# Query pieces, scores and routes of the first two tiles at other batches in a PEER decoder step

## The chip, the cores and the metric

The kernel runs on one core of a Trainium2 chip. The metric is the time of the program on the device in microseconds (us), median of several executions. A core has a TensorE (PE in the profile) for matrix products, a VectorE (DVE), a ScalarE (ACT), a GpSimd (POOL) and a SyncE (SP); each runs its own queue of instructions in order and waits on semaphores. Sixteen DMA engines carry transfers that SP and POOL issue.

## The reference

One decoder layer for a prompt of 512 tokens and 8 samples of 8 tokens (64 rows), D = 1024, float32. The mixing half (mLSTM and dilated attention, merged through gates) comes first. The second half is a PEER expert retrieval, which fills most of the time:

```
q = (hb @ wq).reshape(blk, P_HEADS, P_QDIM)          # 8 heads, 256 wide
s1 = einsum('thd,nd->thn', q[..., :128], k1)         # 128 keys each
s2 = einsum('thd,nd->thn', q[..., 128:], k2)
v1, i1 = top_k(s1, 16); v2, i2 = top_k(s2, 16)
sc, pos = top_k(v1 + v2 over all 256 pairs, 16)      # 16 experts of 16384
eidx = take_along_axis(i1 * 128 + i2, pos)
g = softmax(sc)
act = gelu(einsum('td,thkd->thk', hb, u[eidx]))
out = einsum('thk,thkd->td', g * act, v[eidx])
```

## The kernel before

Tokens stand on the 128 partitions, in tiles 0 to 3 of the prompt and tile 4 of the samples. A **block** is one tile with one head (for tile 4, two heads on two halves of the partitions); there are 36, and BLOCKS lists their order: tile 0 with heads 0 to 3, tile 1 with heads 3 to 0, tiles 0 and 1 in turn with heads 4 to 7, then tiles 2 and 3, then tile 4. A block needs 16 **rows**: row n of the ring is one gather of 1 MB, an expert's u and v (2 x 1024 floats) for each of 128 tokens. Two rows make a **batch** g, so block b has batches 8b to 8b + 7.

For every batch, in each engine's own queue: POOL gathers two rows into ring slots (line 2064) once the slot's last user is done; DVE takes the dot product of u with the token's input (line 2468, `dots_of`); ACT makes gelu, weight and a diagonal of it (lines 2300, 2305, 2309, `diags`); PE multiplies that diagonal with v and adds it up in PSUM (line 2215), which frees the slots. The ring has 8 slots for rows 0 to 39, 10 from row 40 on and 12 later. From row 42 to the growth to 12, row n follows row n - 10 in its slot.

Before a block's rows can be gathered it is **routed**: PE computes the query in **pieces** (`query`, line 2081; one half of one head's query for tile 0, tile 1 or both, 8 steps over D from the weights `pr_wq`), ACT copies each piece out (`query_taken`, line 2254; a piece waits until the one before it is copied, as there is one bank), PE multiplies with the keys (`scores`, line 2092), ACT copies the scores (line 2271), DVE finds the 16 experts (`route`, lines 2422 to 2460), with one exponential on ACT in the middle (`route_exp`, line 2276). Pieces 4 to 17 and the scores and routes of blocks 2 to 15 have places by hand: piece_place, score_place, scored_place and route_place give the batch at which each stands in its engine's queue; piece n is copied two batches after its place. On PE a batch's sums come first, then scores, then a piece, then other work; on DVE and ACT the route and the copies come ahead of that batch's dots and diagonals.

The weights of a round (1 MB; a round is one head's two or four pieces) are loaded into one buffer, line 1776: SP issues them when the last piece of the round before is computed, and SP's queue walks through the batches in order, with the loads of the gate weights `side_unit` (lines 2011 and 2013) in between.

Other work stands at fixed batches in the same queues: units of the merge for tile 1 up to batch 6 (`unit1`, lines 2132 and 2139); tile 1's output product in four halves at batches 11 to 14 (`product`, line 2106); its squares on ACT at 16, mean on DVE at 17 (`product_mean`, line 2490), trunk at 18, input at 19, turned on PE at 19; from batch 14 on, for every three batches, a gate (line 2147) and a branch product (line 2156) of the other tiles, whose sigmoid is on ACT three batches later.

Of the kernel before, what the change touches and what calls it, by code (L numbers as in the profile page):

```python
# [1719 lines left out]
ALONE = 4  # L1720
# [9 lines left out]
TILE0, TILE1, BOTH, OTHERS = slice(0, P), slice(P, GROUPED), slice(0, GROUPED), slice(GROUPED, T)  # L1730
# [16 lines left out]
def piece_place(n):  # L1747


    r, h, half, span = PIECES[n]  # L1750
    if span == TILE0:
        return half + (3, 8)[h - 2]
    if span == TILE1:
        return half + (21, 25, 31, 38)[ALONE - 1 - h]
    if span == OTHERS and h == OTHER_HEADS[0]:
        return 117 + half
    slow = 2 * (h if span == BOTH else PH + OTHER_HEADS.index(h)) - 3
    return PER * slow + 4 + 2 * half

# [2 lines left out]
PER = TOPK // BATCH  # L1762
FIRST_LOOPED = 4
PIECE_AT = {piece_place(n): n for n in range(FIRST_LOOPED, len(PIECES))}


def taken_place(n):
    return piece_place(n) + 2
# [59 lines left out]
FIRST_ROUTE, ROUTE, SCORE, SCORED = 3, 6, 2, 4  # L1828
# [3 lines left out]
def score_place(b):  # L1832


    return {2: 7, 3: 12, 4: 24, 5: 28, 6: 36, 16: 120}.get(b, PER * (b - 2) + SCORE)


def scored_place(b):
    return {2: 9, 3: 14, 4: 26, 5: 30, 6: 38, 16: 122}.get(b, PER * (b - 2) + SCORED)


def route_place(b):
    return {2: 10, 3: 15, 4: 27, 5: 32, 6: 40, 16: 123}.get(b, PER * (b - 2) + ROUTE)


SCORE_AT = {score_place(b): b for b in range(2, len(BLOCKS))}
SCORED_AT = {scored_place(b): b for b in range(2, len(BLOCKS))}
ROUTE_AT = {route_place(b): b for b in range(2, len(BLOCKS))}


# [950 lines left out]
```

## Time and profile before

| | us |
|---|---|
| median of 3 executions | 2342.45 (2340.18 to 2342.76) |
| the profiled execution | 2351.81 |
| span of its instructions | 2350.0 |
| PE busy in it | 1761.5 (75%) |
| DVE busy in it | 1231.1 (52%) |
| ACT busy in it | 744.0 (32%) |
| POOL busy in it | 703.4 (30%) |

The profile is one execution, with times in us from the first instruction. It moved 887.28 MB at a mean of 378 GB/s. The stretch of the batches is 766 to 2330 us; batch 3 is summed at 795 us, batch 21 at 899. In a row of the timeline the columns are start, duration, engine, line, operation, output and inputs, count, and in brackets the idle time before it and what ended that.

### The profile page before, as it was taken

The numbers are of one execution on the slowest core, as the hardware profiler recorded it, in microseconds if no ns is written. First come the engines' busy times: TensorE is split into PE (matmuls) and PEld (weight loads), VectorE is DVE, ScalarE is ACT, GpSimd is POOL, SyncE is SP. The second block draws the span as 40 slices with busy tenths as digits, with TensorE's granted clock in tenths as the row PEclk, the third lists the DMA queues.
The fourth block names the chain that finished last, engine by engine and source line by source line (L and its number), as shares of the span: only waits on it lengthen the run. The fifth ranks groups of instructions, "written<-read, shape, count | busy, mean of one in ns | idle before, by whom it ended". The sixth has DMA issues, their size and how long they took to land.

```text
span 2350.0 us, 30070 instructions
## 1 busy us (share of the span) xinstructions
PE 1761.5 (75%) x11440; PEld 971.4 (41%) x11440; DVE 1231.1 (52%) x3173; ACT 744.0 (32%) x2204; POOL 703.4 (30%) x702
## 2 busy tenths in 40 slices
PE   7999999989998888888884655655656665654554
PEld 5777458867876544443441212211212221211111
DVE  2000011254333585676565775777676675767764
ACT  3000012322332353444333433433232232334422
POOL 0000101111020343334333444344434434343441
PEclk9999999998999989999997878787877876787787
DMA  9988868779978999999999999999999999999996
GB/s 394 346 331 323 341 233 320 266 270 359 364 281 311 419 364 420 419 419 420 419 418 376 398 412 398 386 419 419 420 420 419 419 413 414 396 420 419 421 420 278
DMA packets 128204, 887.28 MB, mean 378 GB/s; under 512 B 16016, under 2 KB 17328, under 8 KB 42044
## 3 DMA queue, kind: packets, MB, share of 16 engines
q0 software_dynamic: 85760, 691.32, 72.7%
q1 hardware_dynamic: 41348, 193.92, 21.5%
q8 instruction: 90, 1.47, 0.3%
q14 instruction: 54, 0.44, 0.0%
q10 hardware_dynamic: 952, 0.13, 0.0%
HBM read 872.96 MB, written 99.39 MB: 414 GB/s over the span
## 4 chain that ended last, share of the span: by engine, by line
DMA 31%; DVE 17%; PE 15%; issue 3%; ACT 3%; POOL 2%; ACTq 0%; POOLq 0%; DVEq 0%
DMA pr_ring<-in_uv,pr_idx 25%; PE ps L2215 8%; DVE pr_ring L2468 4%; DMA merged<-in_uv,pr_idx 4%; PE ps L2081 3%; POOL pr_ring L2064 1%; PE ps L2106 1%; ACT pr_coef L2305 1%; DVE pr_hot L2448 1%; DVE pr_hot L2452 1%; DVE pr_ind L2426 1%; DMA x_later<-in_x_prompt 1%; DMA trunk<-in_uv,pr_idx 1%; DVE pr_ind L2423 1%; DVE pr_pick L2455 1%
## 5 line engine op out<-in xcount | busy, mean ns | idle before, releaser
L2215 PE MATMUL ps<-pr_ring,pr_diag 64*64 64x512 f32 (+1 forms) x3836 | 612.4, 733 | 512.2 <-ACT pr_diag L2309 511.7
L2064 POOL DMA_INDIRECT pr_ring<-in_uv,pr_idx x504 | 548.8, 1089 | 952.7 <-PE ps L2215 816.7
L2215 PEld LDWEIGHTS ps<-pr_ring,pr_diag 64*64 64x64 f32 (+1 forms) x3836 | 152.2, 156 | 885.9 <-ACT pr_diag L2309 693.1
L2468 DVE CUSTOM_DVE_ANT_0 pr_ring<-pr_ring,h_later 128x1024 f32<-128x1024 f32 x270 | 325.5, 1227 | 208.6 <-DMA pr_ring<-in_uv,pr_idx 208.0
L2300 ACT ACTIVATE pr_gel<-pr_dots 128x2 f32<-128x2 f32 x288 | 58.3, 203 | 719.2 <-DVE pr_dots L2468 718.6
L2468 DVE CUSTOM_DVE_ANT_0 pr_ring<-pr_ring,h_first 128x1024 f32<-128x1024 f32 x119 | 142.9, 1225 | 110.0 <-DMA pr_ring<-in_uv,pr_idx 109.8
L2468 DVE CUSTOM_DVE_ANT_0 pr_ring<-pr_ring,h_second 128x1024 f32<-128x1024 f32 x115 | 138.4, 1225 | 83.6 <-DMA pr_ring<-in_uv,pr_idx 83.3
L2309 ACT ACTIVATE pr_diag<-fold,pr_coef 128x64 f32<-128x64 f32 x576 | 164.4, 332 | 0.0
L2081 PE MATMUL ps<-trunk,pr_wq 128*128 128x128 f32 (+2 forms) x640 | 148.5, 390 | 10.8 <-ACT trunk L2254 9.7
L2305 ACT ACTIVATE pr_coef<-pr_gel,pr_wgt 128x1 f32<-128x1 f32 x576 | 138.2, 287 | 27.9 <-ACT pr_gel L2300 1.7
L2081 PEld LDWEIGHTS ps<-trunk,pr_wq 128*128 128x128 f32 x640 | 111.3, 211 | 76.8 <-issue 43.6
L480 PE MATMUL ps<-trunk,ap_ring 128*128 128x288 f32 x384 | 127.1, 413 | 1.5 <-DVE trunk L328 1.5
L481 PE MATMUL ps<-trunk,ap_ring 128*128 128x288 f32 x384 | 125.3, 408 | 0.0
L451 POOL DMA_DIRECT2D out_win_s<-in_cache x54 | 26.4, 492 | 283.4 <-PE ps L481 209.5
L523 PE MATMUL ps<-ap_ring,trunk 128*128 128x512 f32 x192 | 83.5, 594 | 0.0
L2300 ACT ACT_TABLE_LOAD x64 | 82.1, 1283 | 1.2
L481 PEld LDWEIGHTS ps<-trunk,ap_ring 128*128 128x128 f32 x384 | 73.4, 191 | 20.4
L480 PEld LDWEIGHTS ps<-trunk,ap_ring 128*128 128x128 f32 x384 | 71.6, 191 | 23.9 <-issue 5.4
L2147 PE MATMUL ps<-trunk,side_unit 128*128 128x320 f32 x256 | 73.8, 442 | 0.0
L558 DVE COPY vS<-ps 64x512 f32<-64x512 f32 x3 | 2.1, 693 | 136.6 <-PE ps L512 136.6
L376 DVE TENSOR_TENSOR late_rows<-ps,late_bias 128x512 f32<-128x512 f32 x2 | 1.4, 692 | 135.0 <-PE ps L366 135.0
L2215 PE MATMUL ps<-merged,pr_diag 64*64 64x512 f32 (+1 forms) x396 | 70.6, 749 | 0.0
(365 smaller groups left out, 2427.5 us busy)
## 6 DMA issues: line engine op xcount, KB each, us to landing
out_win_s<-in_cache POOLq DMA_DIRECT2D x64, 1020.0 KB, 8.2
side_unit<-in_w_merge SPq DMA_DIRECT2D x36, 768.0 KB, 8.6
sa_ring<-in_cache SPq DMA_DIRECT2D x24, 1024.0 KB, 9.3
pr_wq<-in_peer_wq SPq DMA_DIRECT2D x18, 1024.0 KB
late_ring<-in_w_ada SPq DMA_DIRECT2D x8, 2048.0 KB, 15.8
sa_ring<-in_kcacheB SPq DMA_DIRECT2D x16, 1024.0 KB, 6.6
out_win_s<-in_cache POOLq DMA_DIRECT2D x16, 1008.0 KB, 8.3
ap_ring<-in_w_attn_qk SPq DMA_DIRECT2D x5, 2048.0 KB, 27.9
```

The source lines that it names most:

```text
L451: pool.dma_start(dst, src).then_inc(k.s_roll, 16)
L480: pe.matmul(ps[:, left, 0:TH], w[:, c, j * P:(j + 1) * P], hT[:, c, 0:TH], **on)
L481: return pe.matmul(ps[:, right, 0:TH], w[:, c, j * P:(j + 1) * P], hT[:, c, TH:T], **on)
L523: mm = pe.matmul(ps[0:tile_rows(j), u % 2, :], tokens, w[:, c, :], start=c == 0, stop=c == KD - 1)
L2064: pool.indirect_dma_start(row(n), None, d["uv"], bass.IndirectOffsetOnAxis(ap=idx[:, b % 4, j:j + 1], axis=0)).then_inc(arrived[slot(n)], 16)
L2081: mm = pe.matmul(ps[:, QUERY_BANK, 0:cols.stop - cols.start], e.wq[:, c, half * P:(half + 1) * P], e.h2T[:, c, cols], start=c == 0, stop=c ...
L2147: mm = pe.matmul(ps[:, SIDE_BANK, 0:REST], front.unit[:, u % 2, c, :], k.hT[:, c, rest_cols], start=c == 0, stop=c == KD - 1)
L2215: mm = pe.matmul(ps[half * TS:(half + 1) * TS, bank + t, :], diag[tokens, slot(n), :], row(n)[tokens, o:o + CHUNK], start=b == OPENING[i] ...
L2300: act.activation(gel[:, o:o + BATCH], dots[:, o:o + BATCH], ACT.Gelu).then_inc(s_gel, 1)
L2305: act.activation(coef[:, o + j:o + j + 1], gel[:, o + j:o + j + 1], ACT.Copy, scale=wgt[:, b % 4, at:at + 1]).then_inc(s_cf, 1)
L2309: act.activation(diag[:, o + j, :], k.fold[:], ACT.Copy, scale=coef[:, o + j:o + j + 1]).then_inc(s_dg, 1)
L2468: ins = dve.tensor_tensor_reduce(u, u, e.h2(BLOCKS[b][0]), 1.0, 0.0, ALU.mult, ALU.add, dots[:, slot(n):slot(n) + 1])
```

## The change

Places of batches alone are changed; no instruction is added or taken away. Pieces 6 and 7 (head 3 for tile 0) go from batches 8 and 9 to 10 and 11; pieces 10 to 15 (heads 2, 1, 0 for tile 1) each go three batches back, 25 to 28 up to 39 to 42; pieces 16 and 17 (head 4 for both tiles) from 44 and 46 to 48 and 50. The copies go with them. Scores, their copies and the routes of blocks 3, 5, 6, 7 and 8 follow. As SP issues the weights of a round at the batch of the last piece before it, those loads move too: for the rounds that start with pieces 12, 14, 16 and 18, from batches 26, 32, 39 and 46 to 29, 35, 42 and 50.

```diff
     if span == TILE0:
-        return half + (3, 8)[h - 2]
+        return half + (3, 10)[h - 2]
     if span == TILE1:
-        return half + (21, 25, 31, 38)[ALONE - 1 - h]
+        return half + (21, 28, 34, 41)[ALONE - 1 - h]
     if span == OTHERS and h == OTHER_HEADS[0]:
         return 117 + half
+    if span == BOTH and h == ALONE:
+        return 48 + 2 * half
...
 def score_place(b):
-    return {2: 7, 3: 12, 4: 24, 5: 28, 6: 36, 16: 120}.get(b, PER * (b - 2) + SCORE)
+    return {2: 7, 3: 14, 4: 24, 5: 31, 6: 37, 7: 45, 8: 53, 16: 120}.get(b, PER * (b - 2) + SCORE)
...
 def scored_place(b):
-    return {2: 9, 3: 14, 4: 26, 5: 30, 6: 38, 16: 122}.get(b, PER * (b - 2) + SCORED)
+    return {2: 9, 3: 16, 4: 26, 5: 33, 6: 39, 7: 47, 8: 55, 16: 122}.get(b, PER * (b - 2) + SCORED)
...
 def route_place(b):
-    return {2: 10, 3: 15, 4: 27, 5: 32, 6: 40, 16: 123}.get(b, PER * (b - 2) + ROUTE)
+    return {2: 10, 3: 17, 4: 27, 5: 34, 6: 41, 7: 48, 8: 56, 16: 123}.get(b, PER * (b - 2) + ROUTE)
```

By the old rule, blocks 7 and 8 had scores at 42 and 50, copies at 44 and 52, routes at 46 and 54. The change gives piece by piece, as before and after: lead of the weights' issue to the piece that needs them, in batches, 4, 3, 5, 6, 5 and 6, 6, 5, 6, 6 for the rounds that start with pieces 6, 10, 12, 14 and 16, and 14 and 10 for piece 18.

## Rows read from the trace of the kernel before

**Rows 1.** The page: what the DMA engines moved, in 40 equal slices

```profile
GB/s 394 346 331 323 341 233 320 266 270 359 364 281 311 419 364 420 419 419 420 419 418 376 398 412 398 386 419 419 420 420 419 419 413 414 396 420 419 421 420 278
```

**Rows 2.** The windows view by stage, with its line of columns

```profile
core 0: us, PE busy (x) PEld busy (x) DVE busy (x) ACT busy (x) POOL busy (x), PEclk, DMA share, GB/s
...
840.00:880.00 40.00, 39.94 (x191) 16.29 (x192) 31.53 (x80) 21.31 (x57) 18.65 (x16) 0.93 0.91 338
880.00:1230.00 350.00, 300.55 (x1669) 158.41 (x1669) 220.43 (x544) 142.93 (x408) 134.68 (x121) 0.93 1.01 419
```

**Rows 3.** The chain that ended last, in order: start, duration, what

```profile
836.58 1.23 DVE pr_ring L2468
...
840.06 6.45 PE ps L2215 x32
...
879.74 16.76 DMA pr_ring<-in_uv,pr_idx
```

**Rows 4.** Timeline of PE: pieces 6 and 7

```profile
825.27 2.05 PE L2081 MATMUL ps<-trunk,pr_wq 128*128 128x128 f32 x16
...
833.96 3.78 PE L2081 MATMUL ps<-trunk,pr_wq 128*128 128x128 f32 x16 [4.75 <-ACT trunk L2254]
```

**Rows 5.** Timeline of PE: sums, pieces and gates that follow an idle time elsewhere

```profile
795.51 3.69 PE L2215 MATMUL ps<-pr_ring,pr_diag 64*64 64x512 f32 x16 [5.60 <-ACT pr_diag L2309]
799.13 3.09 PE L2081 MATMUL ps<-trunk,pr_wq 128*128 128x128 f32 x16
...
938.82 5.70 PE L2147 MATMUL ps<-trunk,side_unit 128*128 128x320 f32 x16
...
971.97 3.64 PE L2215 MATMUL ps<-pr_ring,pr_diag 64*64 64x512 f32 x16 [6.24 <-ACT pr_diag L2309]
975.54 2.05 PE L2081 MATMUL ps<-trunk,pr_wq 128*128 128x128 f32 x16
977.43 4.47 PE L2147 MATMUL ps<-trunk,side_unit 128*128 128x320 f32 x16
```

**Rows 6.** Timeline of PE: sums of batches 15, and 16 with 17

```profile
871.35 1.95 PE L2215 MATMUL ps<-pr_ring,pr_diag 64*64 64x512 f32 x16
...
875.58 3.66 PE L2215 MATMUL ps<-pr_ring,pr_diag 64*64 64x512 f32 x32
```

**Rows 7.** The windows view, 842 to 846 us, columns as in rows 2

```profile
842.00:846.00 4.00, 4.00 (x28) 1.03 (x20) 3.12 (x7) 1.70 (x8) 2.58 (x3) 0.53 0.69 233
```

**Rows 8.** Timeline of POOL: gathers behind long waits

```profile
842.35 0.94 POOL L2064 DMA_INDIRECT pr_ring<-in_uv,pr_idx  x1 [11.52 <-PE ps L2215]
...
872.74 0.94 POOL L2064 DMA_INDIRECT pr_ring<-in_uv,pr_idx  x1 [5.55 <-PE ps L2215]
...
946.34 0.94 POOL L2064 DMA_INDIRECT pr_ring<-in_uv,pr_idx  x1 [13.47 <-PE ps L2215]
```

**Rows 9.** Timeline of DVE: route of block 3, next dot product, tile 1's mean

```profile
853.11 0.29 DVE L2422 MAX8 pr_val<-pr_sc 128x8 f32<-128x128 f32 x1 [1.26 <-ACT pr_sc L2271]
...
862.87 1.22 DVE L2468 CUSTOM_DVE_ANT_0 pr_ring<-pr_ring,h_first 128x1024 f32<-128x1024 f32 x1
...
868.63 0.16 DVE L2490 TENSOR_TENSOR op_ss<-op_ss 128x1 f32<-128x1 f32 x1 [1.10 <-ACTq L2318]
```

**Rows 10.** Timeline of DVE: a dot product that waits for its row

```profile
889.65 1.22 DVE L2468 CUSTOM_DVE_ANT_0 merged<-merged,h_first 128x1024 f32<-128x1024 f32 x1 [1.25 <-DMA merged<-in_uv,pr_idx]
```

**Rows 11.** Timeline of ACT: a table load and the gelu behind it

```profile
873.29 1.28 ACT L2300 ACT_TABLE_LOAD   x1
874.59 0.20 ACT L2300 ACTIVATE pr_gel<-pr_dots 128x2 f32<-128x2 f32 x1
```

**Rows 12.** The waits view, PE, 760 to 1140: us in total, times, longest

```profile
PE ps L2081 <- ACT trunk L2254: 9.7, 3, 4.8
```

**Rows 13.** Timelines of SP and PE: a round's weights and piece 10

```profile
908.84 0.33 SPq L1776 DMA_DIRECT2D pr_wq<-in_peer_wq  x1
...
926.68 2.49 PE L2081 MATMUL ps<-trunk,pr_wq 128*128 128x128 f32 x16
```

## The prediction

> **What bounds the kernel now.** I read the page's slices first [rows 1]: from the fourteenth slice on the core moves mostly 412 to 421 GB/s, with its deepest dip, 364, in the slice that begins at 822 us (those of 376 to 398 from 1234 us on, the twenty-second slice, lie behind the batches changed). The table of stretches puts that dip in place [rows 2]: from 840 to 880 us the DMA engines move 338 GB/s while TensorE is busy 39.94 of 40 us, and from 880 to 1230 us they move 419 GB/s with a busy share of 1.01. So the batches that the change touches (8 to 56) fall into two regimes. In the second the transfers set the pace, and a wait on any compute engine is free as long as rows stay queued. In the first TensorE sets it. What the dip costs is (419 - 338) GB/s x 40 us = 3.24 MB, or 7.7 us at 419 GB/s; no change of order in this stretch can gain more.
>
> The chain that ended last says why [rows 3]. VectorE's route of block 2 (batch 10) ends at 836.58, the dots and ScalarE's diagonals of batch 10 follow, TensorE begins that batch's sums at 840.06 (3.48 us after the route), and the chain then stays on TensorE for 38 us, through the four halves of tile 1's output product and the first gate, until GpSimd can issue rows again (879.74). A row needs its ring slot back, which batch g's sums free, and until row 40 there are eight slots. The reader should see that there is no slack on TensorE from 840 to 880, and none on the transfers from 880 on.
>
> **Query pieces 6 and 7 (batches 8, 9 to 10, 11): the term that counts.** Before, both ran ahead of the chain [rows 4]: piece 6 at 825.27, piece 7 at 833.96, after a wait of 4.75 us for ScalarE's copy of piece 6, which stood behind the exponential of route 2. That wait cost nothing, as TensorE then idled anyway until the sums of batch 10. Taking both away there gains at most 0.3 us for the sums of batch 9, and the transfers are at full rate until 842 us, so 0. After, both stand inside the chain. The nearest row for batch 10 is a block of sums out of idle, followed by a piece [rows 5]: sums from 795.51, piece from 799.13, next work at 802.2, so 6.6 to 6.7 us at a clock that is 1.2 GHz most of the way (3.69 us for 16 matmuls that take 1.95 at 2.4 GHz [rows 6]). Batch 11 adds sums of 1.88 and a piece of 1.9. The first half product then starts at 840.06 + 6.6 + 1.9 + 1.9 = 850.4, and before at 840.06 + 6.45 = 846.5 [rows 3]: +3.9 us. The lower bound is two pieces at 2.4 GHz, 3.6; the upper, one of them wholly at 1.2 GHz, 3.8 + 1.9 = 5.7. I take 3.9, the like sequence. The scores of block 3 leave batch 12 and come back in batch 14, both in the chain: 0. ScalarE's copies (batches 12, 13) now wait for TensorE, and the diagonals of those batches queue behind them, but batch 12's are ready at 846.7 + 0.3 + 1.3 = 848.3 and wanted at 854.
>
> So the sums of batch 15 start at 871.35 + 3.9 = 875.3 [rows 6]. The transfers have run dry before that (in the kernel before, 842 to 846 moved 233 GB/s [rows 7], and GpSimd waited until 872.74 for batch 15 [rows 8]); the rows served until then are the same in number, so all bytes behind them start 3.9 us later. From there the transfers are the bound to the end and nothing gives the time back: **+3.9 us**.
>
> **Route of block 3 (batch 15 to 17).** Before, it ran from 853.11 to 862.87, 9.76 us, hidden behind TensorE's backlog [rows 9]. After, it stands behind the mean of tile 1's product, which ScalarE releases when the product is done: 868.63 + 3.9 = 872.5. With the copy of the scores the route runs from about 873.0 to 882.8, the dots of batch 17 queue behind it, and its sums start 3.5 us later, 886.3. TensorE has ended batch 16 by 875.3 + 4.2 + 1.9 = 881.4 [rows 6], so here is a **new idle of 4.9 us**, where batch 17 before followed at once. Out of idle the sums take 3.7 and the gate behind them 5.70 [rows 5], so batch 18's sums start at 895.7, and its first freed slot is issued 1.4 later, 897.1 (as 872.74 after 871.35). Is a row still in transit then? Transfers resume at 876.7 + 2.1 = 878.8 (2.1: from the issue at 842.35 until the loss of 842 to 846, 4 x (1 - 233/419) = 1.8 us, was over, an estimate). Before row 46 they have eight rows (38 to 45; 40 and 41 take new slots) at 2.48 us, the spacing of landings (1.25 of waiting and 1.23 of dot product) [rows 10], and one weight unit, 768 KB or 1.9 us: until 900.5. Row 46 arrives at 897.1 + 2.1 = 899.2. Margin 1.3 us: no further loss, bounds 0 and +3. I take +0.3 for a queue this thin.
>
> The Trainium skill (DMA: Bandwidth & Descriptors, Specifications) gives a limit of about 358 GB/s from HBM for a core; the trace shows 419, so the trace decides. By the skill's figure, an estimate, a row of 1 MB would take 2.9 us, the eight rows would last until about 904 and the margin would be near 5 us.
>
> At batch 17 ScalarE now does root, exponential, sigmoid and gelu in turn, each with a table load. A load takes 1.28 us, and the gelu starts 0.02 us after it [rows 11], so gelu's table is in by 883.5, ahead of the dots at 885.3: 0. The Trainium skill (ScalarE: Activation LUTs, What ACT_TABLE_LOAD costs) adds a drain of 1.38 us to each switch, 2.66 in all; the trace shows none. By it, an estimate, the diagonals would come some 0.8 us later and the margin would fall to about 0.5.
>
> **Pieces 10 to 17, scores and routes of blocks 5 to 8.** All lie in the stretch at 419 GB/s. What goes: TensorE's waits for ScalarE's copies, 9.7 us in three [rows 12], the 4.75 above among them; the two others lie where rows are queued, worth 0. What comes: pieces right after the routes of blocks 5, 6 and 7. The nearest row is in the kernel before, where sums out of idle at 971.97 were followed by a piece at 975.54 and a gate at 977.43 [rows 5] with the transfers at full rate. GpSimd's longest pause, 13.47 us up to 946.34 [rows 8], did not open a gap either. I take 0, bounds 0 and +3 (one piece at 1.2 GHz that finds the queue empty). The indices of block 5 are wanted by GpSimd when batch 35 is summed; its route at 34 is ahead of that in VectorE's order, so the wait is bounded by the route that stands there anyway.
>
> **Weights.** They are issued when the last piece of the round before is done, so their lead goes from 4, 3, 5, 6, 5 batches to 6, 6, 5, 6, 6. In the shortest case before they were issued at 908.84 and the piece ran at 926.68, straight behind the sums [rows 13]; no wait for weights is in the trace, so a longer lead is worth 0. On SyncE's queue the moved loads pass no unit load that TensorE is near to wanting. Bytes are the same.
>
> **Sum.** 3.9 + 0.3 = +4.2 us. The profiled execution takes 2351.81 us (2350.0 of span), 0.4% above the median 2342.45; the stretch is the same, so I add to the median: **2346.7 us**, +0.18%. About 0.2%, 4.7 us, is what a measurement of this kernel can tell from no change, so the forecast stands close below the line.
>
> **Rivals.** (a) *A second gap behind route 3*, clearly slower. It decides when batch 18's first slot is issued later than about 898.4; each us beyond costs one. With the gate behind batch 17 at 1.2 GHz throughout (8.9, twice 4.47, for 5.70 [rows 5]) it is 1.9 us over, and gaps after routes 6 or 7 would add up to 3: 2349 to 2352, middle 2350. For it: the margin of 1.3. Against: the pause and the piece after a route that left no gap before [rows 5, 8]. (b) *No change*: the shift of 3.9 does not reach the end, because unprofiled executions have more rows queued at 870 us than the profiled one; then 2341 to 2344. Against: TensorE's chain has no idle in 38 us. (c) *Faster*: the 9.7 us of waits were on the path after all and TensorE stays ahead at 840; at most the 7.7 us of the dip, 2335. Against: the largest of these waits ends 6 us before the sums that start the chain [rows 3, 4]. That the weights' lead is what held the pieces would belong here; no row shows it.
>
> **How the numbers follow.** Forecast 0.58 (0.36 of it under the line, 0.22 over, since it lies 0.5 us below), (a) 0.22, (b) 0.14, (c) 0.06. Slower 0.22 + 0.22 = 0.44; within 0.36 + 0.14 + 0.01 = 0.51; faster 0.05. The range goes from the middle of (b) to the top of (a), 2342 to 2352, and leaves out (c) and some edges, under 0.2.
>
> **What would show it.** Right: pieces 6 and 7 between the sums of batches 10 and 11 and the first half product; batch 15's sums near 875; 840 to 880 us at about 300 GB/s; route 3 near 873 to 883 and TensorE idle in it; 419 GB/s from 885 to 1230. Wrong: batch 15's sums near 871, or a rate below 400 in 890 to 1230, or 840 to 880 above 350 GB/s.

## The result and the profile after

The changed kernel takes 1.0025 of the time before, 95% interval 1.0018 to 1.0033 (19 of the 20 executions of each). One execution of each kernel, 2431.86 us before and 5466.32 us after, was a slow one and is left out. On a median before of 2343.69 us the ratio is +5.9 us, 4.2 to 7.7, so some 2349.6 us; the medians of the 19 lie further apart, 2343.59 and 2351.58, 8.0 us. The size of the change is therefore known only to a few us. The forecast was +4.2 us, +0.18%: the lower end of the interval. The outcome lies on the slower side of the line of 0.2% (the interval begins below it), to which the prediction had given 0.44 against 0.51 for "within"; and its size is that of rival (a), 2349 to 2352 us, whose mechanism the rows below do not show. The profiled execution of the changed kernel has a span of 2346.2 us, less than the 2350.0 before; single executions of either kernel differ by some 10 us (2339.76 to 2350.10 before, 2344.41 to 2354.17 after), so totals of two profiles say nothing here, and all comparisons of traces below are made from one event that both have, the start of batch 10's sums (840.06 before, 833.92 after).

Timeline of PE after; the lines of its helpers are two higher than before (2217 sums, 2083 pieces, 2108 the product, 2149 gates):

```profile
820.81 2.98 PE L2217 MATMUL ps<-pr_ring,pr_diag 64*64 64x512 f32 x16 [2.17 <-ACT pr_diag L2311]
833.92 3.69 PE L2217 MATMUL ps<-pr_ring,pr_diag 64*64 64x512 f32 x16 [10.13 <-ACT pr_diag L2311]
837.54 2.57 PE L2083 MATMUL ps<-trunk,pr_wq 128*128 128x128 f32 x16
840.03 1.95 PE L2217 MATMUL ps<-pr_ring,pr_diag 64*64 64x512 f32 x16
841.91 2.05 PE L2083 MATMUL ps<-trunk,pr_wq 128*128 128x128 f32 x16
843.80 3.60 PE L2108 MATMUL ps<-op_w,merged 128*128 128x512 f32 x8
...
868.61 1.95 PE L2217 MATMUL ps<-pr_ring,pr_diag 64*64 64x512 f32 x16
...
879.63 3.61 PE L2217 MATMUL ps<-pr_ring,pr_diag 64*64 64x512 f32 x16 [4.85 <-ACT pr_diag L2311]
883.17 4.57 PE L2149 MATMUL ps<-trunk,side_unit 128*128 128x320 f32 x16
887.67 1.95 PE L2217 MATMUL ps<-pr_ring,pr_diag 64*64 64x512 f32 x16
```

TensorE's one idle of 10.13 us before batch 10 stands where piece 7 ran before [rows 4]. Pieces 6 and 7 now stand behind the sums of batches 10 and 11, and the product starts 9.88 us after batch 10; before it was 6.4 [rows 3]. Batch 15 starts 34.69 us after batch 10, against 31.29 before [rows 3, 6]: 3.4 us more. Then comes the new idle, 4.85 us before batch 17.

Timelines after, of POOL, of DVE, and of ACT:

```profile
836.20 0.94 POOL L2066 DMA_INDIRECT pr_ring<-in_uv,pr_idx  x1 [11.20 <-PE ps L2217]
...
870.00 1.13 POOL L2066 DMA_INDIRECT pr_ring<-in_uv,pr_idx  x1 [8.08 <-PE ps L2217]
...
889.07 1.10 POOL L2066 DMA_INDIRECT pr_ring<-in_uv,pr_idx  x1 [4.17 <-PE ps L2217]
```

```profile
865.89 0.16 DVE L2492 TENSOR_TENSOR op_ss<-op_ss 128x1 f32<-128x1 f32 x1 [6.38 <-ACTq L2320]
...
866.40 0.29 DVE L2424 MAX8 pr_val<-pr_sc 128x8 f32<-128x128 f32 x1 [0.16 <-ACT pr_sc L2273]
...
876.15 1.22 DVE L2470 CUSTOM_DVE_ANT_0 pr_ring<-pr_ring,h_first 128x1024 f32<-128x1024 f32 x1
```

```profile
873.34 1.28 ACT L2345 ACT_TABLE_LOAD   x1
874.63 0.44 ACT L2345 ACTIVATE x_later<-ps 128x320 f32<-128x320 f32 x1
875.09 1.28 ACT L2302 ACT_TABLE_LOAD   x1
878.57 0.20 ACT L2302 ACTIVATE pr_gel<-pr_dots 128x2 f32<-128x2 f32 x1 [2.20 <-DVE pr_dots L2470]
```

GpSimd's first gather for batch 15's slots comes 33.8 us after its first for batch 10's; before, 30.4 [rows 8]. VectorE waits 6.38 us for tile 1's mean, then runs route 3 for 9.75 us, and the dots of batch 17 follow. ScalarE's gelu table is in 2.2 us before it is needed.

The windows view after, from batch 10 on (columns as in rows 2), and the waits view of PE in the stretch that answers to [rows 12]:

```profile
833.92:873.92 40.00, 40.00 (x200) 18.71 (x204) 20.55 (x58) 12.88 (x44) 13.71 (x14) 0.94 0.84 308
...
878.92:1228.92 350.00, 302.86 (x1694) 159.05 (x1695) 226.57 (x560) 147.15 (x415) 138.54 (x120) 0.93 1.01 419
```

```profile
PE ps L2217 <- ACT pr_diag L2311: 62.2, 15, 10.1
PE ps L2094 <- ACT trunk L2256: 0.4, 1, 0.4
```

The line of the diagonals in the kernel before, from the view of [rows 12]:

```profile
PE ps L2215 <- ACT pr_diag L2309: 42.6, 20, 6.2
```

In the 40 us behind batch 10 the transfers move 308 GB/s, before 338 [rows 2]: 30 x 40 / 419 = 2.9 us of transfer lost. In the 5 us behind that it is 411, where the kernel before has 412, and then 419 in both: no second gap opens, and nothing comes back. Over the 395 us behind batch 10 the mean is 411 GB/s before and 408 after, which is 2.8 us of transfer still. The wait of pieces for ScalarE's copies, 9.7 us before [rows 12], is gone from the list, and the time is longer all the same: TensorE's wait for diagonals took its place (62.2 us here, 42.6 in the stretch of [rows 12]).

### The profile page after: what moved, and what is told of

Its sections match the earlier page's. It is cut to its first block, busy times and chain, and to the rows that moved or that the text cites. A ratio compares the mean times of both kernels' runs of the same rounds, so it can differ in the third digit from the quotient of the medians.

```text
span 2346.2 us, 30068 instructions
## 1 busy us (share of the span) xinstructions
PE 1761.1 (75%) x11440; PEld 964.4 (41%) x11440; DVE 1229.8 (52%) x3173; ACT 742.4 (32%) x2202; POOL 701.3 (30%) x702
## 4 chain that ended last, share of the span: by engine, by line
DMA 27%; PE 18%; DVE 17%; issue 3%; ACT 3%; POOL 2%; ACTq 0%; POOLq 0%; DVEq 0%
DMA pr_ring<-in_uv,pr_idx 20%; PE ps L2217 10%; DMA merged<-in_uv,pr_idx 7%; DVE pr_ring L2470 4%; PE ps L2083 4%; POOL pr_ring L2066 2%; PE ps L2149 1%; PE ps L2108 1%; ACT pr_coef L2307 1%; DVE pr_hot L2450 1%; DVE pr_hot L2454 1%; DVE pr_ind L2428 1%; DVE pr_ind L2425 1%; DVE pr_pick L2457 1%; DMA trunk<-in_uv,pr_idx 1%
## 5 line engine op out<-in xcount | busy, mean ns | idle before, releaser
L2217 PE MATMUL ps<-pr_ring,pr_diag 64*64 64x512 f32 (+1 forms) x3836 | 621.0, 741 | 516.0 <-ACT pr_diag L2311 515.8
```

Source lines behind the costliest of these rows:

```text
L2217: mm = pe.matmul(ps[half * TS:(half + 1) * TS, bank + t, :], diag[tokens, slot(n), :], row(n)[tokens, o:o + CHUNK], start=b == OPENING[i] ...
```

## The experiments

Theory: pieces 6 and 7 lie in TensorE's unbroken work from batch 10 to batch 15, at whose end the empty transfers get new rows, and cost what they take there; the rest of the change costs and gives nothing. Rivals: route 3 behind tile 1's mean costs (its idle of 4.85 us is new); the later pieces and routes cost; and, as the first measurement lay above the forecast, something beside these.

**e1: the change again**, beside its parts.

> The changed kernel itself, beside its parts. Theory (pieces 6 and 7 now run inside TensorE's unbroken chain from batch 10 to 15): +3.4 to +4 us over the kernel before, ratio about 1.0016. Rival (something of the change costs beside that): +6 us, ratio 1.0025, as first measured.

Measured 1.0024 (1.0014 to 1.0035), +5.6 us. The first measurement repeats. Its size is the rival's rather than the theory's 1.0016, though the interval holds both: the timing exceeds what the chain on TensorE gives (see what stays open).

**e2: only pieces 6 and 7 and block 3.**

```diff
-        return half + (3, 8)[h - 2]
+        return half + (3, 10)[h - 2]
...
-    return {2: 7, 3: 12, 4: 24, ...
+    return {2: 7, 3: 14, 4: 24, ...
...
-    return {2: 9, 3: 14, 4: 26, ...
+    return {2: 9, 3: 16, 4: 26, ...
...
-    return {2: 10, 3: 15, 4: 27, ...
+    return {2: 10, 3: 17, 4: 27, ...
```

> Only pieces 6 and 7 to batches 10 and 11 and the scores, copy and route of block 3 to 14, 16 and 17; all later places as in the kernel before. Theory: the whole loss is here, +3.4 to +4 us and the same as the full change within the noise. Rival (later pieces and routes cost): 2 to 3 us less than the full change.

Measured 1.0027 (1.0015 to 1.0039), +6.3 us: the whole loss is here.

**e3: only the later places** (the change with the four lines above as in the kernel before).

> Only the later places: pieces 10 to 17, scores and routes of blocks 5 to 8 as in the change, block 3 and pieces 6 and 7 as before. Theory: 0, ratio 1.0000 within 0.1%, and a flat 419 GB/s from batch 20 to 60. Rival (later pieces cost): +2 to +3 us. A gain, if TensorE's two removed waits there counted: up to -4.9 us.

Measured 1.0001 (0.9990 to 1.0011). Pieces 10 to 17, blocks 5 to 8 and the weights' longer lead are worth nothing either way, to about 2.5 us. Its windows view from 880 us on:

```profile
880.00:1230.00 350.00, 298.60 (x1676) 156.00 (x1668) 220.40 (x556) 142.38 (x407) 133.68 (x119) 0.93 1.01 419
```

**e4: only the scores, copy and route of block 3** (of e2 the last three pairs, pieces 6 and 7 as before).

> Pieces 6 and 7 stay at batches 8 and 9; only scores, copy and route of block 3 go to 14, 16 and 17. Theory: TensorE idles some 5 us before batch 17 and nothing is lost, ratio 1.0000 within 0.1%. Rival (route 3 behind tile 1's mean opens a gap): +2 to +5 us.

Measured 1.0002 (0.9990 to 1.0013). Its timeline of PE, and the clock just before batch 10 (PE alone: busy, granted clock, DMA share, GB/s):

```profile
831.12 3.78 PE L2081 MATMUL ps<-trunk,pr_wq 128*128 128x128 f32 x16 [5.04 <-ACT trunk L2254]
837.22 1.95 PE L2215 MATMUL ps<-pr_ring,pr_diag 64*64 64x512 f32 x16 [2.32 <-ACT pr_diag L2309]
...
877.32 3.69 PE L2215 MATMUL ps<-pr_ring,pr_diag 64*64 64x512 f32 x16 [4.85 <-ACT pr_diag L2309]
```

```profile
833.00:835.00 2.00, 1.90 (x9) 0.50 0.99 410
835.00:837.00 2.00, 0.00 (x0) 0.88 1.05 434
```

The idle of 4.85 us before batch 17 is there in full, and the time is not longer by anything that can be told: up to 3.0 us by the interval, and up to 2.1 by that of e5, which has the same route and idle. The rows show a second thing. Piece 7 before the idle ran at 1.2 GHz, the clock then rose to 2.4 GHz while TensorE idled, and batch 10 took 1.95 us instead of 3.69. In the kernel before, whose order is the same up to there, the clock stayed at 1.2 GHz through the idle (the same columns):

```profile
838.00:840.00 2.00, 0.00 (x0) 0.50 0.98 406
840.00:842.00 2.00, 1.94 (x12) 0.50 1.03 430
```

Where piece 7 stands before batch 10, that batch starts at full clock in one of four traces; where the two pieces stand behind it and nothing fills the idle, in none of five (the change, e1, e2, e5, e12).

**e5: the pieces' length, order kept.**

```diff
-                    for c in range(KD):
+                    steps = 1 if n in (6, 7) else KD
+                    for c in range(steps):
```

> The change, with pieces 6 and 7 computed in one of their eight steps (the queries of head 3 for tile 0 are incomplete, and block 3 gathers other experts). Order, copies and route as in the change. Theory (the pieces' length in the chain is the cost): some 3.5 to 4 us of the loss go, +1.5 to +2.5 us remain (TensorE starts batch 10 at 1.2 GHz after a longer idle), ratio about 1.001. Rival (the order of copies and route costs, not the length): +5.5 us stay, ratio 1.0024.

Measured 1.0001 (0.9992 to 1.0009). Timeline of PE:

```profile
840.88 0.80 PE L2084 MATMUL ps<-trunk,pr_wq 128*128 128x128 f32 x2
...
843.72 0.49 PE L2084 MATMUL ps<-trunk,pr_wq 128*128 128x128 f32 x2
...
868.86 1.95 PE L2218 MATMUL ps<-pr_ring,pr_diag 64*64 64x512 f32 x16
```

The loss is gone, more fully than expected: batch 15 follows batch 10 (837.25) by 31.61 us, as before. Same order, copies and route as in the change, so the length of the two pieces is the cause. (Block 3's other experts are gathered only for batches 24 on, behind this stretch.)

**e12: the length doubled.**

```diff
-                    for c in range(KD):
+                    for c in tuple(range(KD)) * (2 if n in (6, 7) else 1):
```

> The change with the matmuls of pieces 6 and 7 run twice (the result is the same). Theory (each us of TensorE in the chain from batch 10 to 15 is a us of the total): 3.6 us more at 2.4 GHz than the change, 4.5 at most, so +9 to +10.5 us over the kernel before, ratio 1.0040 to 1.0045. Rival (TensorE's time only opens a gap elsewhere, whose size is set by other things): as the change, 1.0025.

Measured 1.0028 (1.0019 to 1.0038), +6.6 us (4.5 to 8.9), against +9 to +10.5 expected. Timeline of PE:

```profile
838.05 4.24 PE L2083 MATMUL ps<-trunk,pr_wq 128*128 128x128 f32 x32
...
844.10 3.84 PE L2083 MATMUL ps<-trunk,pr_wq 128*128 128x128 f32 x32
...
872.58 1.95 PE L2217 MATMUL ps<-pr_ring,pr_diag 64*64 64x512 f32 x16
```

Batch 15 is 38.15 us behind batch 10 (834.43), 6.9 more than before, and the loss of transfers in the trace follows one for one (the table below). The total against the kernel before fits that; against the change it is only 0.7 us more where 3.5 were due. My expectation had stacked the pieces' 3.6 us on the +5.9 that was measured for the change, and so carried along whatever of that was not the pieces. By the timing alone this is a miss: the theory's 1.0040 lies outside the interval, and the rival's 1.0025 inside it. What speaks against the rival is the trace, where the transfers lose what the doubled pieces take; that the total follows the pieces' length from 3.4 to 6.9 us is not shown.

**e9: the pieces ahead of the idle.**

```diff
-        return half + (3, 8)[h - 2]
+        return half + (3, 7)[h - 2]
```

> The kernel before with pieces 6 and 7 at batches 7 and 8: ahead of route 2, without the wait for ScalarE, and with nothing more in the chain from batch 10 on; TensorE idles some 10 us until batch 10, as in the change. Theory (what counts is work inside the chain, and the clock at batch 10 a little): 0 to +2 us, ratio 1.0000 to 1.0008. Rival (TensorE's wait for the copy of piece 6 was worth something): -2 to -4 us.

Measured 1.0005 (0.9991 to 1.0019), +1.2 us (-2.1 to +4.5). Timeline of PE:

```profile
838.14 6.49 PE L2215 MATMUL ps<-pr_ring,pr_diag 64*64 64x512 f32 x32 [8.99 <-ACT pr_diag L2309]
```

Like the change it has no wait for a copy and one long idle (8.99 us) before batch 10, which starts at 1.2 GHz; batch 15 is 31.32 us behind it. So removing TensorE's wait gives no gain that can be told, and the idle no harm, though the 1 to 2 us that a slow batch 10 might cost lie inside the interval.

**e7 and e8: the clock.** Matmuls that nobody reads, in the idle before batch 10, in the changed kernel and in the kernel before.

```diff
+                def filler(n):
+                    pe.wait_ge(s_quad_taken, 3)
+                    for _ in range(n):
+                        pe.matmul(ps[:, SIDE_BANK, 0:P], keysT[:, 0, :], e.h2T[:, 0, TILE0], start=True, stop=True)
...
# in the changed kernel, behind the pieces of the batch
+                        if g == 9:
+                            pe.wait_ge(s_ex, 3)
+                            filler(12)
...
# in the kernel before, ahead of the pieces and behind them
+                        if g == 9:
+                            filler(16)
...
+                        if g == 9:
+                            filler(8)
```

> The change, with 12 matmuls of 128 columns, whose result nobody reads, on TensorE after the sums of batch 9, once ScalarE has done the exponential of route 2: they end about 1 us before batch 10. Theory 2 (the moved pieces also no longer warm the clock ahead of batch 10): batch 10 starts at 2.4 GHz, 2 us of the loss come back, +3.5 us, ratio 1.0015. If only the pieces' length counts: the loss stays, 1.0024.

> The kernel before with 16 such matmuls after the sums of batch 9 and 8 after piece 7. If the clock at batch 10 counts: batch 10 always starts at 2.4 GHz, -1 to -2 us, ratio 0.9993. If it does not: 1.0000.

Measured e7 1.0013 (1.0004 to 1.0022), e8 0.9990 (0.9981 to 0.9999), as the clock would have it. Timelines of PE, e7, then e8, then e11 (below), which has e8's filler:

```profile
835.45 5.28 PE L2189 MATMUL ps<-trunk,pr_keysT 128*128 128x128 f32 x24 [4.89 <-ACT pr_ex L2286]
841.71 1.95 PE L2222 MATMUL ps<-pr_ring,pr_diag 64*64 64x512 f32 x16 [0.99 <-ACT pr_diag L2319]
```

```profile
832.40 1.95 PE L2187 MATMUL ps<-trunk,pr_keysT 128*128 128x128 f32 x16
836.62 5.36 PE L2220 MATMUL ps<-pr_ring,pr_diag 64*64 64x512 f32 x32 [2.27 <-ACT pr_diag L2318]
```

```profile
841.19 1.95 PE L2234 MATMUL ps<-pr_ring,pr_diag 64*64 64x512 f32 x16 [2.20 <-ACT pr_diag L2332]
```

In e7 batch 10 runs at 2.4 GHz (1.95 us) and batch 15 comes 32.43 us behind it, 2.3 less than in the change. By the middle values half of the loss comes back with more work on TensorE; the intervals of e7 and of the change overlap. In e8 batch 10 began at 2.4 GHz after 2.27 us without work, and the granted clock was 0.50 from 838 to 840 us, so that a part of batches 10 and 11 ran slower (5.36 us for two; 3.66 at full clock [rows 6], 6.45 before [rows 3]). In e11, after 2.20 us without work, batch 10 ran at 2.4 GHz throughout. So the filler makes a fast batch 10 likely and not certain.

**e6: route 2 earlier** in the kernel before.

```diff
-    return {2: 7, 3: 12, 4: 24, ...
+    return {2: 6, 3: 12, 4: 24, ...
...
-    return {2: 9, 3: 14, 4: 26, ...
+    return {2: 7, 3: 14, 4: 26, ...
...
-    return {2: 10, 3: 15, 4: 27, ...
+    return {2: 8, 3: 15, 4: 27, ...
```

> The kernel before with scores, copy and route of block 2 at batches 6, 7 and 8 (from 7, 9 and 10). If VectorE's route at batch 10 is what puts TensorE late into the product, TensorE has light batches to catch up in and the dip from 840 to 880 us shrinks: -2 to -5 us, ratio 0.998 to 0.999. If the product and the gate alone make the dip: 0.

Measured 1.0000 (0.9988 to 1.0013). The idle moves to before batch 8, and pieces 6 and 7 come to lie behind it; the light batches that I had hoped for are filled by them, so no loss can be told with the pieces behind the idle where that idle ends two batches earlier:

```profile
835.19 3.35 PE L2215 MATMUL ps<-pr_ring,pr_diag 64*64 64x512 f32 x16 [9.13 <-ACT pr_diag L2309]
838.47 2.05 PE L2081 MATMUL ps<-trunk,pr_wq 128*128 128x128 f32 x16
```

**e10 and e11: a ninth ring slot from row 16 on**, alone and with e8's filler.

```diff
+NINTH = 16
...
+    if n < NINTH:
+        return n % OWN
+    if n < JOINED:
+        return (n - NINTH + OWN) % (OWN + 1)
...
+                        if n == NINTH:
+                            pool.wait_ge(s_unit, 14)
```

> The kernel before with a ninth ring slot from row 16 on (dots, coefficients and diagonals indexed by row number instead of slot). If the dip is rows not yet issued because slots are not back, one row more in flight is worth one row's transfer, 2.5 us: ratio 0.999. If the dip has another cause: 1.0000.

> Both: the ninth slot from row 16 on and the filler matmuls of e8. If the two add: -3 to -5 us, ratio 0.998 to 0.9987, ahead of both kernels.

Measured 0.9996 (0.9986 to 1.0005) and 0.9996 (0.9987 to 1.0005): no gain that can be told. The windows view of e10, POOL alone (busy, clock, DMA share, GB/s), and its timeline of POOL show where it went:

```profile
808.26:818.26 10.00, 6.98 (x8) 1.00 0.90 338
```

```profile
807.64 0.94 POOL L2078 DMA_INDIRECT pr_ring<-in_uv,pr_idx  x1 [11.63 <-PE ps L2153]
```

The ninth slot still holds a unit of the merge until batch 4, GpSimd waits 11.63 us for it with the later rows queued behind, and the transfers lose ahead of batch 10 more than they gain after: 404 GB/s for 419 in the 66 us before it (2.4 us), 358 for 346 in the 45 us behind it (1.3 us). The slot from row 20 or 24 on was not tried.

**The traces side by side**, from batch 10's sums; GB/s is the rate of the 45 us that begin there, and the loss is (346 - rate) x 45 / 419. (e6 is left out: its chain begins at batch 8.)

| kernel | batch 10, us | to batch 15, us | more than before | GB/s | loss, us | ratio of times |
|---|---|---|---|---|---|---|
| before | 840.06 | 31.29 | | 346 | | 1 |
| e3 later places only | 835.42 | 31.28 | 0.0 | 343 | 0.3 | 1.0001 |
| e9 pieces at 7 and 8 | 838.14 | 31.32 | 0.0 | 346 | 0.0 | 1.0005 |
| e4 route 3 only | 837.22 | 29.08 | -2.2 | 361 | -1.6 | 1.0002 |
| e8 before, filler | 836.62 | 30.20 | -1.1 | 349 | -0.3 | 0.9990 |
| e5 short pieces | 837.25 | 31.61 | 0.3 | 343 | 0.3 | 1.0001 |
| e7 change, filler | 841.71 | 32.43 | 1.1 | 341 | 0.5 | 1.0013 |
| the change | 833.92 | 34.69 | 3.4 | 319 | 2.9 | 1.0025 |
| e1 the change again | 836.35 | 34.53 | 3.2 | 311 | 3.8 | 1.0024 |
| e2 early part only | 841.61 | 35.09 | 3.8 | 306 | 4.3 | 1.0027 |
| e12 double pieces | 834.43 | 38.15 | 6.9 | 280 | 7.1 | 1.0028 |
| e10 ninth slot | 838.26 | 31.51 | 0.2 | 358 | -1.3 | 0.9996 |
| e11 ninth slot, filler | 841.19 | 29.08 | -2.2 | 385 | -4.2 | 0.9996 |

Across the traces with eight slots (all but the last two), a us of TensorE between batches 10 and 15 is a us of lost transfer, to within 1 us, over a range of 9 us.

## Why the prediction was right, point by point

- *What bounds.* Held: 419 GB/s in the 350 us from 45 us behind batch 10 on in every trace of the table (418 in e11), the dip before it, TensorE all but without idle between batches 10 and 15.
- *Pieces 6 and 7, +3.9.* The term that counts, right in place and sign: e2 has the whole loss, e5 takes it away by the pieces' length alone. Its size in three traces: 3.4, 3.2 and 3.8 us on TensorE, 2.9 to 4.3 of transfer. The first two lie below my lower bound of 3.6, which left out that batch 11's sums get shorter: 1.95 us behind piece 6, where batches 10 and 11 together had taken 6.45 [rows 3]. In the trace of the change batch 10 and piece 6 took 6.1 us for the 6.6 of the like sequence; the clock rose earlier.
- *Piece 7's old place priced at 0.* This step was probably mis-sized. The prediction takes batch 10 at 1.2 GHz, as in its one trace, before as after, and so without saying it prices at nothing what piece 7 ahead of batch 10 does for the clock. e4 shows an execution of the same order where batch 10 started at 2.4 GHz: 2.2 us less between batches 10 and 15. So the time before may well be a mixture of such executions; the change has none of them in its traces, and e7 gives back about half of the loss by filling the idle. With all executions before as in e4, the loss would be 34.7 - 29.1 = 5.6 us; with all as in [rows 3], 3.4.
- *Route 3.* The idle before batch 17, forecast 4.9 us, measured 4.85; the sums behind it 3.61 (3.7 forecast). The gate behind them took 4.57 and not 5.70, since the clock was back. No second gap: the mechanism of rival (a) did not happen, the +0.3 was not needed, and e4, whose gate took 5.71 as forecast, finds nothing for the route to 3.0 us. That the measured size is nearer to (a)'s 2350 us than to the forecast's 2346.7 is chance as far as the rows go, and so is part of the forecast's fit: its sum has 0.3 that did not occur and leaves out some 2 us that are not explained. The gelu's table was in ahead of the dots, and the load before it (873.34, 1.28 us) was followed by its activation within 0.01 us, with no drain in the rows: where the Trainium skill (ScalarE: Activation LUTs, What ACT_TABLE_LOAD costs) adds 1.38 us to a switch, this trace again has none.
- *Later pieces, routes, weights: 0.* e3: 1.0001. The two waits for copies that were removed there were worth nothing.
- *Rivals (b) and (c).* No shift vanished before the end that the times show, and no wait removed gave a gain that can be told (e3, e9).
- *What to see.* I wrote about 300 GB/s from 840 to 880 us and batch 15 near 875 us; in the profiled execution everything lies 6 us earlier, and from batch 10 it is 308 GB/s and 34.7 us (35.2 forecast). Read at the fixed times that I gave, it is 325 GB/s and 868.61 us, and the second would have counted as a sign of being wrong: signs in time should have been given from batch 10.

**What stays open.** The traces give 3 to 4.3 us, the timing 4.2 to 7.7. The clock at batch 10 can fill that gap, but how often an execution of the kernel before has it at 2.4 GHz there is not known: of the four traces with pieces 6 and 7 as before and no filler (before, e3, e4, e10), one. Two runs do not bear it out: e5, with the long idle and short pieces, should by that have kept 1 or 2 us and kept none that can be told (up to 2.1 by its interval), and e12 should have cost 7.9 to 8.9 us and cost 6.6 (4.5 to 8.9). So the clock's share of 1 to 2 us is supported by e4, e7 and e8 and not measured by itself, and a part of the gap may be scatter of the timing: by their traces from batch 10 to the end of the span, before, e3, e5 and e9 take 1506.1 to 1509.9 us (mean 1507.7), the change, e1 and e2 1510.1 to 1512.3 (mean 1511.3), 3.6 more.

## What to carry to other kernels

In this kernel a wait that TensorE spent while it had nothing else to do cost nothing that could be told, and work that ran in that wait was free; moving the work to get rid of the wait can carry it into the stretch where that engine sets the pace. Before moving a step by hand, find the last idle of its engine ahead of the bottleneck and keep the step on the near side of it. And compare two traces from a common event, by bytes moved, when single executions scatter by more than the effect.

## What the runs showed of the hardware

- The granted clock rose from 1.2 to 2.4 GHz while TensorE was idle, shortly after 3.78 us of work at 1.2 GHz had ended (e4, 835 to 837 us, mean 0.88), and the next sums ran in 1.95 us; in the kernel before the same work and an idle of the same 2.32 us left it at 1.2 GHz, 3.69 us or so for the same sums (0.50 from 838 to 842 us). It differs between executions.
- Single profiled executions of nearly the same program begin batch 10 anywhere from 833.9 to 841.7 us, far more than what the change costs.
